# The down weights of later experts move from SyncE's DMA queue to ScalarE's

## The edit

The down weights of the first eight experts stay with SyncE. Those from the ninth on are issued by ScalarE on its own DMA queue: when ScalarE has copied the output of tile g, and so the down matmuls of tile g are over, it reads the number of each expert whose down slot that tile held, and starts its transfer. SyncE's stream then holds gate/up halves only.

```diff
@@ moe
     home = [g for g, tile in enumerate(plan) for _ in range(tile.n)]
+    order = [col for tile in plan for col in tile.cols]
@@ sync
                         behind_shared = e[i]
                         continue
-                    if at >= DN_SLOTS:
-                        sp.wait_ge(y_ps, 2 * home[at - DN_SLOTS] + 2)
-                    load_down(sp, a, m, layer, at, e[i], m.dn_landed[at % DN_SLOTS])
+                    if at < DN_SLOTS:
+                        load_down(sp, a, m, layer, at, e[i], m.dn_landed[at % DN_SLOTS])
@@ scalar
                     act.copy(m.ys[:, 0, 512 * h:512 * (h + 1)], pt[:, 3 - h, :]).then_inc(y_hi, 1)
                 act.wait_ge(y_hi, 2 * g + 2)
+                for at in range(DN_SLOTS, E):
+                    if home[at - DN_SLOTS] == g:
+                        act.wait_ge(tab_ready, 1)
+                        expert = act.value_load(m.tab[0:1, order[at]:order[at] + 1], min_val=0, max_val=E - 1)
+                        load_down(act, a, m, layer, at, expert, m.dn_landed[at % DN_SLOTS])
```

## The program it belongs to

```python
scores = jax.nn.sigmoid(h @ router_w)
...                                   # group-limited choice of 8 experts a token, gates normalised
def expert_block(args):
    rows, e = args
    xb = h[rows]
    return (jax.nn.silu(xb @ w_gate[e]) * (xb @ w_up[e])) @ w_down[e]
...
routed = zeros.at[row_tok].add(yb * row_w[:, None])
shared = (jax.nn.silu(h @ s_gate) * (h @ s_up)) @ s_down
```

## Where the time went without the edit

| | |
|---|---|
| time, median of 3 (lowest to highest) | 1608.02 us (1607.64 to 1610.63) |
| profiled execution: its time, its span | 1610.92 us, 1608.4 us |
| granted TensorE clock, mean | 0.967 |
| TensorE busy | 1470.6 us (91%) |
| VectorE, ScalarE busy | 659.5 us (41%), 407.7 us (25%) |
| main DMA queue, share of 16 engines | 81.1%, 528.62 MB |
| HBM over the span | 329 GB/s |
| idle of PE before L1198, first group | 45.9 us, mostly ended by a gate/up transfer |
| issue to landing of a gate/up half in `gu`, of down weights in `dn` | 25.9 us, 27.1 us |

### Its profile

How to read it: one execution, slowest core, us unless ns; L and a number is a source line. 1 busy time by engine, 2 the same in 40 slices (tenths; PEclk the granted TensorE clock), 3 DMA queues, 4 the chain that set the end, 5 groups by cost and what they waited for, 6 DMA issues and landing times. The chain is left out here.

```text
span 1608.4 us, 20957 instructions
## 1 busy us (share of the span) xinstructions
PE 1470.6 (91%) x7898; PEld 766.0 (48%) x7898; DVE 659.5 (41%) x1336; ACT 407.7 (25%) x715; POOL 3.7 (0%) x6
## 2 busy tenths in 40 slices
PE   4999999999979999999989857997999999998964
PEld 2655656566545444444434316744544444443431
DVE  2577777778335222222222216935422222222222
ACT  3333333334131121212212112033212212121211
POOL 0000000000000000000000000000000000000000
PEclk9999999999989999999999978998999999999997
DMA  9675576536546999999999967365899999999994
GB/s 379 272 274 225 221 275 256 219 124 238 197 194 273 394 423 420 422 421 421 420 421 420 421 265 320 98 234 242 312 391 421 421 420 421 421 422 421 420 421 202
DMA packets 76639, 529.97 MB, mean 330 GB/s; under 512 B 8869, under 2 KB 12389, under 8 KB 17530
## 3 DMA queue, kind: packets, MB, share of 16 engines
q1 hardware_dynamic: 76538, 528.62, 81.1%
HBM read 526.45 MB, written 2.14 MB: 329 GB/s over the span
## 5 line engine op out<-in xcount | busy, mean ns | idle before, releaser
L1198 PE MATMUL pt<-gu,bc 128*32 128x512 f32 (+1 forms) x1600 | 264.8, 611 | 45.9 <-DMA gu<-in_gate_up 28.6
L388 PE MATMUL pa<-hT,gu 128*128 128x512 f32 (+1 forms) x512 | 198.1, 543 | 1.9 <-ACT hT L601 1.9
L1450 DVE TENSOR_REDUCE wsl<-pt 64x1 f32<-64x3 f32 (+2 forms) x128 | 20.3, 158 | 437.9 <-PE pt L1212 435.5
L1198 PEld LDWEIGHTS pt<-gu,bc 128*32 128x32 f32 (+1 forms) x1600 | 80.7, 122 | 223.4 <-issue 223.2
L1198 PE MATMUL pt<-guy,bc 128*64 128x512 f32 (+1 forms) x384 | 148.5, 613 | 3.9 <-DMA gux<-in_gate_up 3.9
L1198 PE MATMUL pt<-gux,bc 128*64 128x512 f32 (+1 forms) x320 | 148.6, 618 | 0.0
L388 PEld LDWEIGHTS pa<-hT,gu 128*128 128x128 f32 x512 | 97.1, 191 | 91.0 <-issue 86.9
L1468 DVE TENSOR_TENSOR ys<-pt,ys 128x512 fp32r<-128x512 f32 x104 | 72.0, 692 | 159.0 <-ACT ys L1295 159.0
L1175 PE MATMUL pa<-ys,st 128*128 128x512 f32 x416 | 123.3, 419 | 2.9 <-DVE ys L1468 2.9
L1286 ACT ACTIVATE sg<-pt 128x256 f32<-128x256 f32 x52 | 20.0, 385 | 399.9 <-PE pt L1198 399.9
L1234 PE MATMUL pt<-dn,actT 128*64 128x512 f32 (+1 forms) x576 | 109.4, 597 | 2.6 <-DMA dn<-in_down 2.6
(11 more groups left out here) (346 smaller groups left out, 1757.2 us busy)
## 6 DMA issues: line engine op xcount, KB each, us to landing
gu<-in_gate_up SPq DMA_DIRECT2D x176, 1024.0 KB, 25.9
dn<-in_down SPq DMA_DIRECT2D x64, 1024.0 KB, 27.1
guy<-in_gate_up SPq DMA_DIRECT2D x40, 1024.0 KB, 26.1
gux<-in_gate_up SPq DMA_DIRECT2D x40, 1024.0 KB, 26.5
hT<-in_down SPq DMA_DIRECT2D x32, 1024.0 KB, 26.9
dn<-in_ada_rest SPq DMA_DIRECT2D x28, 1024.0 KB, 16.5
gu<-in_w_in SPq DMA_DIRECT2D x7, 3072.0 KB, 11.0
dnz<-in_down SPq DMA_DIRECT2D x16, 1024.0 KB, 26.6
```

The lines of the kernel that those rows point to most:

```text
L388: mm = pe.matmul(out[:, 0:2 * T - t0], w[:, k, :], c.hT[:, k, t0:2 * T], start=k == 0, stop=k == KD - 1)
L1198: mm = pe.matmul(pt[rows, 0, :], XT[:, k, rows], m.gu[own[i] % GU_SLOTS][:, 512 * k:512 * (k + 1)], start=k == 0, stop=k == KD - 1)
L1450: dve.tensor_reduce(m.wsl[rows, :], pieces[rows, i, :], AX.X, ALU.add).then_inc(wsl_ready, 1)
```

## Expected

The prediction took expert-weight transfer at about 421 GB/s as the bound. Twice 5 to 8 us for the layer ends, less 2 to 4 for filled holes, gave about +10 us: 1618 us, range 1606 to 1632 us.

## On the chip

Change in run time: +0.72%.

The kernel after takes 1620.70 us (median of 4 runs, 1619.55 to 1621.32), the kernel before 1608.97 us (median of 4): +11.7 us, ratio 1.0072 with a 95% interval of 1.0059 to 1.0085. The profiled execution took 1620.55 us with a span of 1618.6 us, 10.2 us more than the span before.

What follows compares the result with a forecast made beforehand.

Steps and rivals of the forecast that it cites:

- Bound by the transfer of expert weights, so the last byte lands about when it does now: Expert stage of both layers: DMA engines full at about 421 GB/s, bytes unchanged, so the last byte's landing hardly moves.
- The last downs overtake, and the last byte is a gate/up half: End of each layer: last downs issue once slots free, passing gate/up halves; last tile but one's gate/up complete at 1568.
- This costs 5 to 8 us a layer: Layer end at about 1599 instead of 1594.2 us: 5 us later, up to 8 if the clock is low there.
- Filled holes give back 1 to 2 us a layer: Short holes in expert-weight traffic, such as 550 to 560 us, fill earlier, giving back perhaps 1 to 2 us a layer.
- The last tile begins at 1584 us since TensorE still works on the tile before, and takes 7 us for gate/up: Second layer's end: gate/up complete at 1568 plus about 16 us of PE work gives 1584; then 7 us gate/up.
- ScalarE's time for issuing hides: ScalarE's own time for issuing downs should mostly hide, as it waits 6 us for gate/up in a tile.
- The sum of +10 us: Whole kernel: twice 5 to 8 us, less 2 to 4 for the holes, gives about +10 us: 1618 us.
- The rival: All through the expert stage: shared engines land gate/up halves later, TensorE loses time in all tiles; no chance was given.

## Looking back

### Why the prediction was right, and the step of it that missed

The main cause of the +11.7 us is the order in which the last tile's weights land in each layer. On ScalarE's queue the four down blocks of the last tile overtake its gate/up halves. With the order alone changed on one queue the kernel takes 14.4 us more (1623.48 us), with only the last tile's downs on ScalarE's queue 14.6 us more (1623.75 us), and with the change complete but for the last tile's downs it takes 1603.99 us, 5.1 us less than before and 16.7 less than the changed kernel.

Point by point:

- "Bound by the transfer of expert weights, so the last byte lands about when it does now": held. With the order alone changed, the first layer's traffic runs out between 948 and 952 us, as before (25 and 94 GB/s in the last 2 us of that); with all downs moved it runs out slightly earlier, with 78 GB/s left from 948 to 950 us where it was 270.
- "The last downs overtake, and the last byte is a gate/up half": held. In the second layer ScalarE issues its last down at 1559.6 us, SyncE its last halves until 1573.9 us, and before its down matmuls the last tile waits for no transfer.
- "This costs 5 to 8 us a layer": held. The order alone, on one queue, costs 14.4 us, 7.2 a layer.
- "Filled holes give back 1 to 2 us a layer": somewhat too small. With the last tile's downs put back on SyncE's queue the kernel gains 5.1 us (interval of the ratio 0.9953 to 0.9978), about 2.5 a layer, and from 460 to 600 us, at the start of the first layer's expert stage, the rate is 370 instead of 359 GB/s. That the rate rises is shown; which part comes from SyncE no longer standing behind waits for down slots, and which from the second queue as such, was not separated.
- "The last tile begins at 1584 us since TensorE still works on the tile before, and takes 7 us for gate/up": this step missed, twice and in opposite ways, and only by luck do the two errors cancel. In the trace after, gate/up of the last tile starts at 1586.2 us, but the whole second stage starts 5.3 us later (1103.7 instead of 1098.5), so set beside the times of the kernel before that is 1580.9 (5.3 us less). What TensorE waited for was a gate/up transfer (4.3 us), not its own work on the tile before. The sum had all four downs ahead of the last halves of the tile before, the later two because the down matmuls that free their slots ended at 1537.9 us before the change. After it these matmuls end at 1557.1 us (1551.9 with the 5.3 taken off), and the two downs are issued only at 1558.5 and 1559.6 us, when TensorE was about to begin on that tile. Its gate/up was complete at 1567.5 us, 1562.2 with the 5.3 taken off, where the prediction had 1568; the two blocks of 2.5 us that had not yet gone out would account for 5 of these 5.8 us. Then gate/up of the last tile took 9.9 us instead of 7, with a granted clock of 0.50 from 1586 to 1591 us, after that wait and with halves still landing. The two errors, 3.1 us early and 2.9 us long, cancel: the down matmuls end at 1604.4, 1599.1 with the 5.3 taken off, where the prediction had 1599. The rows after, of the down matmuls, of gate/up of the tile before (its second half) and of the clock:

```profile
1556.55 0.59 PE L1234 MATMUL pt<-dny,actT 128*32 128x512 f32 x1
...
1567.51 0.62 PE L1198 MATMUL pt<-gu,bc 128*32 128x512 f32 x2 [2.13 <-DMA gux<-in_gate_up]
...
1586.00:1591.00 5.00, 4.81 (x24) 1.35 (x28) 0.00 (x0) 0.00 (x0) 0.00 (x0) 0.50 0.38 157
```

- "ScalarE's time for issuing hides": held. Four issues with their reads of the expert numbers take from 1494.8 to 1498.3 us and lie in a wait for gate/up that lasts 6.28 us, and in the kernel before such a wait is as long (6.34 us). TensorE's own waits for ScalarE's evictions sum to 1.0 us in the two expert stages, before to 1.7. The rows of ScalarE after:

```profile
1493.47 0.59 ACT L1295 CAST ys<-pt 128x512 fp32r<-128x512 f32 x1 [1.07 <-PE pt L1234]
1494.77 0.34 ACTq L920 DMA_DIRECT2D dnz<-in_down  x1
1495.83 1.41 ACTq L920 DMA_DIRECT2D hT<-in_down  x2
1497.95 0.34 ACTq L920 DMA_DIRECT2D dny<-in_down  x1
1500.34 0.39 ACT L1286 ACTIVATE sg<-pt 128x256 f32<-128x256 f32 x1 [6.28 <-PE pt L1198]
```

The sum of +10 us came out at +11.7. In the profiled executions the expert stages account for +8.0 of +10.2 us; the rest lies ahead of the first stage (0.8) and between the two (1.4). The stretch between the stages is longer wherever ScalarE's queue carries down weights: 137.3 to 137.6 us in those three kernels, 135.4 and 136.0 us in the two with one queue. Most of this lies in the first matmuls of the convolution module, which take 9.9 to 10.1 us there and 8.8 us in the other two, at a lower granted clock (0.72 after, 0.81 before). It is one profiled execution of each, and why the clock is lower there stays open.

The rival, that gate/up transfers slowed by a shared queue cost time in every tile, was open until the runs. Gate/up halves do land later after issue (28.6 instead of 25.9 us), but they still do with the last tile's downs put back (27.4 us), where the kernel is 5.1 us faster than before. And with only the last tile's downs moved they land after 26.0 us, as before, and yet the kernel takes 14.6 us more. So the median time from issue to landing does not tell the loss. That it costs nothing at all was not shown: no run holds the order fixed and changes this time alone.

### What to carry to other kernels

Where transfers bound a stage, the sum of bytes fixes when the last one lands, and the order decides how much work stands behind it: the last bytes should be those with the least work left. A second queue changes that order without any line that says so, and what it gives in the middle (here 5.1 us over two layers) can be had without the loss by leaving the last few transfers on the queue whose order is wanted. A small test of order (four transfers of 56) tells more than a look at the medians.

### What the runs showed of the hardware

The two queues share one capacity: with both in use the rate late in the stage is 421 GB/s, as with one. What changes is who waits. When ScalarE issues a down, at most three earlier ones of its own are still under way, up to ten transfers on SyncE's queue; its downs land in 13.8 us (median) while SyncE's halves take 28.6. On one queue both took 26 to 27. The Trainium skill, page "DMA: Bandwidth & Descriptors", section "Queues, rings and completion order", says that each DMA engine takes turns between the queues that have work, and the two medians agree with it.

The cost of an issue differs too: a single down issue of ScalarE takes 0.34 us, while with all loads on SyncE's queue one of SyncE's late in the stage takes 1.99 us. In the kernel with the last tile's downs put back SyncE's own last down issue takes 0.33 us. So the time of an issue is not a matter of the engine; it went with how much the queue already held. In the kernel before, SyncE's 118 issues of expert weights with nine or fewer of its earlier transfers still under way took 0.33 us (median), the 203 with ten took 1.99 us and the 47 with eleven 3.00 us. One of ScalarE's issues took 3.8 us with none of its own under way, and that one stays unexplained.

In the second layer the last tile's down matmuls took 3.7 us for 32 after the change, at full clock, where the same ones took 6.2 us before, behind a wait for a transfer and with the granted clock at 0.63 in 1585 to 1590 us. This gives back part of what the order costs, but it does not follow from the missing wait alone: with only the last tile's downs moved, and with the order alone changed, they waited for no transfer either and took 5.4 us in the second layer, in the first of these with a granted clock of 0.70 from 1603.4 to 1609.0 us.
